# Forgetting attention on one core: the high and low parts of a head side by side in one product

## The chip, the cores and the metric

The kernel runs on one core of one Trainium2 chip. The metric is the device time of one execution in microseconds; a kernel's time is the median of its runs. Besides TensorE (matmuls, written PE in the profile), VectorE (DVE), ScalarE (ACT), GpSimd (POOL) and SyncE (SP, which here only issues transfers) work side by side, each through its own instructions in order, and wait for each other through semaphores.

## The reference

Two blocks of a network over 512 positions of 1024 features in fp32: a state-space layer with an MLP, forgetting attention with an MLP, and a second block of three mixers with an MLP. The change touches the forgetting attention alone, 16 heads of 64 features:

```python
def fox_attention(hn, wq, wo, k, v, cum_log_f):
    q = (hn @ wq) * (HEAD_DIM ** -0.5)
    ...
    def one_block(args):
        qb, fq, pq = args
        s = jnp.einsum('bhqd,bhkd->bhqk', qb, k).astype(jnp.float32)
        s = s + fq[..., None] - cum_log_f[:, :, None, :]
        mask = pq[:, None] >= pos_k[None, :]
        s = jnp.where(mask[None, None], s, -jnp.inf)
        p = jax.nn.softmax(s, axis=-1)
        return jnp.einsum('bhqk,bhkd->bhqd', p.astype(v.dtype), v)
    ...
    return o @ wo
```

## The kernel before, in words

**Products in three parts.** Every fp32 operand is split into a high part in the format float32r and a low part, the rounding error, also in float32r. A product is then three matmuls: high x high, high x low and low x high. ScalarE makes the high part by a copy, VectorE the low part by subtracting it from the source.

**A linear.** The weights come as slabs of 128 output features (128 x 1024), loaded by SyncE into four buffers. `split_hi` (ScalarE, line 779) and `split_lo` (VectorE, line 1146) make the parts of the slab two ahead; both belong to the slab that TensorE has just ended, because the buffer becomes free there (semaphore `slab_used`). `linear` (line 409) is 24 matmuls of 512 columns into one of two PSUM banks.

**The stage.** `fox_qkv` runs over 24 slabs, three for each pair of heads (values, queries, keys). Its order is written out by hand, pair by pair, on each engine, and a pair's attention is laid between the linears of the next pair:

- TensorE (lines 625 to 647): values' linear; transposes of the first head's probabilities (`causal_transposes`, line 574); scores of the second head (`fox_scores`, line 598); the first head's values product (`probs_out`, line 614); query linear; transposes for the second head; key linear; its values product; transposes of the next values (`values_turn`); scores of the next pair's first head.
- VectorE (lines 1456 to 1473): `fox_probs` scales the exponentials, `fox_value` reads the values' linear, `causal_lo` makes the low part of the transposed probabilities, `causal_max` the row maxima, `fox_out` the low part of a head's output, `fox_split` (line 1382) reads a query or key linear into the tile T, makes the two heads' low parts and then the low weights of a slab.
- ScalarE (lines 1000 to 1017): high weights, `causal_hi`, `causal_exps`, `fox_out` (high part of the output), `fox_hi` (high parts of queries or keys from T).

A head's 64 features take half of the 128 rows of a query or key tile. Four rows of the other half hold the cumulated forget sums and ones, so that the product adds them; the rest is zero. SyncE writes those rows for each head (line 380). The scores of a head are four blocks of 128 queries against 128, 256, 384 and 512 keys; each block takes the three products and one matmul that adds the mask. The values product takes four blocks of keys, three products each, into `TR[0]`; both heads' values are the 128 columns of the weights, and the 64 rows that belong to the head are read.

```python
                    nc.tensor.matmul(out, qh[rows, q], kh[rows, 0:n], start=True, stop=False)
                    nc.tensor.matmul(out, qh[rows, q], kl[rows, 0:n], start=False, stop=False)
                    nc.tensor.matmul(out, ql[rows, q], kh[rows, 0:n], start=False, stop=False)
```

`TR[0]` also takes the transposes, so those wait until the last head's output has been read (semaphore `x_ready`, counted up by VectorE's `fox_out`).

Of the kernel before, what the change touches and what calls it, by code (L numbers as in the profile page):

```python
# [26 lines left out]
P = 128  # L27
# [119 lines left out]
def two_blocks(nc, a):  # L147
# [23 lines left out]
    FVH, FVL = at("fox_vh", (P4 + 8) * KB, [2, TB, P], F32R), at("fox_vl", (P4 + 12) * KB, [2, TB, P], F32R)  # L171
    F_E = at("fox_e", (P4 + 16) * KB, [NE])
    F_PH, F_PL = at("fox_ph", (P4 + 21) * KB, [NE], F32R), at("fox_pl", (P4 + 26) * KB, [NE], F32R)
    FQH, FQL = at("fox_qh", 48 * KB, [2, L], F32R), at("fox_ql", 52 * KB, [2, L], F32R)
    FKH, FKL = at("fox_kh", 56 * KB, [2, L], F32R), at("fox_kl", 60 * KB, [2, L], F32R)
# [99 lines left out]
    with ctx:  # L275
# [36 lines left out]
        s_qk, s_vt = sem("fox_qk_ready"), sem("fox_v_ready")  # L312
        s_sc, s_mx, s_e, s_p = sem("scores_done"), sem("max_ready"), sem("exp_ready"), sem("probs_ready")
# [32 lines left out]
        def _(sp):  # L346
# [33 lines left out]
            def forget_rows(pair, par):  # L380
                h, f = 2 * pair + par, FROW[par]
                sp.wait_ge(s_sc, 3 * (h - 1))
                for r, (dst, src) in enumerate(((FQH, FPH), (FQH, FPL), (FKH, FNH), (FKH, FNL))):
                    sp.dma_start(dst[f + r:f + r + 1, par, :].bitcast(F32), src[h:h + 1, :].bitcast(F32)).then_inc(s_frow[par], 16)
# [21 lines left out]
        def _(pe):  # L406
# [155 lines left out]
            def causal_scores(qh, ql, kh, kl, rows):  # L562
                for qb in (q for bank in BANKS for q in bank):
                    n = (qb + 1) * P
                    out = CS[qb]
                    q = slice(qb * P, (qb + 1) * P)
                    nc.tensor.matmul(out, qh[rows, q], kh[rows, 0:n], start=True, stop=False)
                    nc.tensor.matmul(out, qh[rows, q], kl[rows, 0:n], start=False, stop=False)
                    nc.tensor.matmul(out, ql[rows, q], kh[rows, 0:n], start=False, stop=False)
# [28 lines left out]
            def fox_scores(h):  # L598
                pair, par = h // 2, h % 2
                pe.wait_ge(s_frow[par], 16 * 4 * (pair + 1))  # L600
                pe.wait_ge(s_qk, 4 * pair + 3 + par)
                causal_scores(FQH[:, par, :], FQL[:, par, :], FKH[:, par, :], FKL[:, par, :], slice(0, P))
# [11 lines left out]
            def probs_out(pair):  # L614

                pe.wait_ge(s_pl, c.up(s_pl))
                causal_values(TR[0], FVH[:, pair % 2], FVL[:, pair % 2], F_PH, F_PL, slice(0, P))
# [7 lines left out]
            for pair in range(HEADS // 2):  # L625
                more = pair + 1 < HEADS // 2
                nxt = qkv[3 * pair + 3:3 * pair + 6]
                if more:
                    linear(nxt[0], AH, AL)
                pe.wait_ge(s_x, X0 + 2 * pair)  # L630
                pe.wait_ge(s_vt, pair + 1)
                causal_transposes(F_E)
                pe.wait_ge(s_e, c.up(s_e, TB))
                fox_scores(2 * pair + 1)
                probs_out(pair)
                if more:
                    linear(nxt[1], XH, XL)
                pe.wait_ge(s_x, X0 + 2 * pair + 1)
                causal_transposes(F_E)
                if more:  # L640
                    linear(nxt[2], AH, AL)
                probs_out(pair)
# [133 lines left out]
        def _(act):  # L776
# [176 lines left out]
            def fox_hi(j, dst):  # L953

                act.wait_ge(s_evac, fox_slab(j).done())
                for par in range(2):
                    hi(dst[HALF[par], par, :], T[HALF[par], :])
# [7 lines left out]
            fox_hi(1, FQH)  # L965
            act.wait_ge(s_rows, 1)

            def forget_rows(par):
                f = FROW[par]
                for r, (dst, src) in enumerate(((FQH, FPH), (FQH, FPL), (FKH, FNH), (FKH, FNL))):  # L970

                    act.dma_start(dst[f + r:f + r + 1, par, :].bitcast(F32), src[par:par + 1, :].bitcast(F32)).then_inc(s_frow[par], 16)
# [13 lines left out]

            def fox_out(par, ch):
                rows = slice(HD * par, HD * par + HD)
                act.wait_ge(s_o, c.up(s_o))
                nc.scalar.activation(row(QH[rows], ch), TR[0][rows, :], ACT.Copy).then_inc(s_oh, 1)  # L990

            def fox_v_hi(par):
                act.wait_ge(s_tp, c.up(s_tp))
                hi(FVH[:, par].rearrange("p b d -> p (b d)"), TR[1][:])
            fox_hi(2, FKH)
# [4 lines left out]
            for pair in range(HEADS // 2):  # L1000
# [4 lines left out]
                causal_exps(F_E)  # L1005
                fox_out(0, pair)
                if more:
                    split_hi(fox_slab(j + 1))
                    fox_hi(j + 1, FQH)
                causal_hi(F_PH)  # L1010
                if more:
                    fox_hi(j + 2, FKH)
                    split_hi(fox_slab(j + 2))
                fox_out(1, pair)
# [119 lines left out]
        def _(dve):  # L1134
# [247 lines left out]
            def fox_split(j, scale, h, l):  # L1382

                sl = Slab(FIRST["fox_qkv"] + j, j, None, 0)
                dve.wait_ge(s_used, sl.done())
                dve.wait_ge(s_qk, c.now(s_qk))
                STT(out=T[:], in0=LIN[sl.at % 2][:], scalar=scale, in1=RB[:], op0=ALU.mult, op1=ALU.mult).then_inc(s_evac, 1)
                for par in range(2):
                    lo(l[HALF[par], par, :], T[HALF[par], :], h[HALF[par], par, :], s_qk)
                split_lo(sl)  # L1390
# [23 lines left out]
            fox_split(1, HD ** -0.5, FQH, FQL)  # L1414
# [8 lines left out]
            fox_split(2, 1.0, FKH, FKL)  # L1423
# [21 lines left out]

            def fox_out(par, ch):
                rows = slice(HD * par, HD * par + HD)
                dve.wait_ge(s_oh, c.up(s_oh))
                TT(row(QL[rows], ch), TR[0][rows, :], f32(row(QH[rows], ch)), ALU.subtract).then_inc(s_x, 1)
                c.up(s_x)  # L1450

            def fox_v_lo(par):
                lo(FVL[:, par].rearrange("p b d -> p (b d)"), TR[1][:], FVH[:, par].rearrange("p b d -> p (b d)"), s_vt)
            causal_max()
            fox_v_lo(0)
            for pair in range(HEADS // 2):
# [5 lines left out]
                causal_max()  # L1462
                fox_out(0, pair)
                fox_probs()
                if more:
                    fox_split(j + 1, HD ** -0.5, FQH, FQL)
                causal_lo(F_PH, F_PL)
                if more:
                    fox_split(j + 2, 1.0, FKH, FKL)
# [220 lines left out]
        def _(pool):  # L1690
# [73 lines left out]
            for t in (FQH, FQL, FKH, FKL):  # L1764
                after(g_.memset(t[:].bitcast(F32), 0.0))
            for par in range(2):
                for t in (FQH, FKH):
# [106 lines left out]
```

## Time and profile before

| | before |
|---|---|
| runs, us | 2511.22, 2519.74, 2520.47; median 2519.74 |
| profiled execution | 2511.2 us, its span 2509.5 us, mean granted clock 0.961 |
| busy in the span | PE 2350.9 us, DVE 1424.9, ACT 860.2, POOL 199.9 |
| pairs of heads | key splits on VectorE some 28.56 us apart |

A time row reads: start, duration, engine, line, operation, output <- input, shape, count of merged instructions, and in brackets how long the engine had stood idle and what released it. Durations of matmuls overlap, so for TensorE the distance from start to start counts. A row merged from several has the time from the first start to the last end.

### The profile page before, as it was taken

The page shows a single profiled execution, that of the slowest core. Times are in us where ns is not written, and L with a number is a line of the kernel's source. Part 1 is how long each engine was busy: PE and PEld are TensorE (multiplying, and loading weights), DVE is VectorE, ACT ScalarE, POOL GpSimd, SP SyncE. Part 2 cuts the span into 40 slices and gives each one's busy share as a digit, 9 for nine tenths or more (in the row PEclk, how much of TensorE's full clock was granted, in tenths as well). Part 3 has the DMA queues.
Part 4 walks back from the last instruction along what each step waited for, and adds up shares of the span by engine and source line. Part 5 has one row for each costly group of instructions (what it writes and reads, how often), then busy time and mean ns, then how long its engine had stood idle before and what let it go on. Part 6 is the DMA issues. An engine that isn't in the chain of part 4 may idle for free.

```text
span 2509.5 us, 30014 instructions
## 1 busy us (share of the span) xinstructions
PE 2350.9 (94%) x10838; PEld 1945.2 (78%) x10838; DVE 1424.9 (57%) x2002; ACT 860.2 (34%) x1284; POOL 199.9 (8%) x154
## 2 busy tenths in 40 slices
PE   3668999999899989999998999999998899999999
PEld 2557788888788877888886778887888688888887
DVE  7833564544867656544447748884446556654443
ACT  3113332222444433222243335544434333332221
POOL 6300300000300012000020000001000001200000
PEclk7757999999999989999999999999999999999999
DMA  2244223232211112223222221123224212323232
GB/s 112 30 78 119 92 93 101 92 101 92 86 60 54 58 42 93 100 93 100 96 97 68 76 67 59 59 68 101 94 99 135 67 60 92 99 94 100 93 101 84
DMA packets 77173, 213.71 MB, mean 85 GB/s; under 512 B 18320, under 2 KB 26768, under 8 KB 76688
## 3 DMA queue, kind: packets, MB, share of 16 engines
q1 hardware_dynamic: 66272, 203.05, 25.0%
q10 hardware_dynamic: 10800, 9.29, 1.5%
q8 instruction: 67, 1.10, 0.2%
q14 instruction: 34, 0.28, 0.0%
HBM read 203.78 MB, written 4.19 MB: 83 GB/s over the span
## 4 chain that ended last, share of the span: by engine, by line
PE 81%; DVE 7%; ACT 4%; POOL 2%; DMA 2%; issue 2%; ACTq 1%; SPq 0%; DVEq 0%; POOLq 0%
PE lin L422 24%; PE lin L423 24%; PE lin L424 24%; DVE w_lo L1151 2%; ACT w_hi L786 2%; DMA ssm_mt<-ssm_kp 1%; PE sc L488 1%; PE tr L582 1%; POOL ssm_cl L1736 1%; DVE t L1178 1%; POOL tmp_c L1735 1%; POOL ssm_cl L1734 1%; DVE acc L1179 1%; ACTq L336 1%; DVE t L1177 1%
## 5 line engine op out<-in xcount | busy, mean ns | idle before, releaser
L786 ACT ACTIVATE w_hi<-w_raw 128x1024 fp32r<-128x1024 f32 x369 | 390.9, 1060 | 1074.8 <-PE lin L424 1072.3
L422 PE MATMUL lin<-x_hi,w_hi 128*128 128x512 f32 x1472 | 594.1, 404 | 3.7 <-DVE w_lo L1151 1.9
L424 PE MATMUL lin<-x_hi,w_lo 128*128 128x512 f32 x1472 | 575.4, 391 | 0.0
L423 PE MATMUL lin<-x_lo,w_hi 128*128 128x512 f32 x1472 | 575.3, 391 | 0.0
L1151 DVE TENSOR_TENSOR w_lo<-w_raw,w_hi 128x1024 fp32r<-128x1024 f32 x369 | 470.5, 1275 | 145.9 <-ACT w_hi L786 145.5
L422 PEld LDWEIGHTS lin<-x_hi,w_hi 128*128 128x128 f32 x1472 | 278.2, 189 | 70.6 <-issue 8.9
L423 PEld LDWEIGHTS lin<-x_lo,w_hi 128*128 128x128 f32 x1472 | 278.2, 189 | 65.0 <-issue 9.4
L424 PEld LDWEIGHTS lin<-x_hi,w_lo 128*128 128x128 f32 x1472 | 277.8, 189 | 58.8
L422 PE MATMUL lin<-q_hi,w_hi 128*128 128x512 f32 x704 | 276.7, 393 | 7.1 <-DVE q_lo L1156 6.2
L424 PE MATMUL lin<-q_hi,w_lo 128*128 128x512 f32 x704 | 275.3, 391 | 0.0
L423 PE MATMUL lin<-q_lo,w_hi 128*128 128x512 f32 x704 | 275.3, 391 | 0.0
L1364 DVE TENSOR_TENSOR resid<-resid,lin 128x512 f32 (+1 forms) x96 | 66.1, 688 | 280.3 <-PE lin L424 279.8
L422 PE MATMUL lin<-a_hi,w_hi 128*128 128x512 f32 x520 | 204.0, 392 | 0.8 <-DVE a_lo L1156 0.8
L423 PE MATMUL lin<-a_lo,w_hi 128*128 128x512 f32 x520 | 202.5, 389 | 0.0
L424 PE MATMUL lin<-a_hi,w_lo 128*128 128x512 f32 x520 | 202.4, 389 | 0.0
L1354 DVE TENSOR_TENSOR t<-lin,rms 128x512 f32<-128x512 f32 x96 | 66.4, 691 | 211.2 <-PE lin L424 210.5
L422 PEld LDWEIGHTS lin<-q_hi,w_hi 128*128 128x128 f32 x704 | 133.3, 189 | 37.0 <-DVE q_lo L1156 8.3
L424 PEld LDWEIGHTS lin<-q_hi,w_lo 128*128 128x128 f32 x704 | 133.0, 189 | 28.0
L423 PEld LDWEIGHTS lin<-q_lo,w_hi 128*128 128x128 f32 x704 | 133.4, 190 | 27.2
L422 PEld LDWEIGHTS lin<-a_hi,w_hi 128*128 128x128 f32 x520 | 97.6, 188 | 21.3 <-DVE a_lo L1156 1.2
L424 PEld LDWEIGHTS lin<-a_hi,w_lo 128*128 128x128 f32 x520 | 97.6, 188 | 20.5
L423 PEld LDWEIGHTS lin<-a_lo,w_hi 128*128 128x128 f32 x520 | 97.7, 188 | 19.9 <-issue 0.2
(397 smaller groups left out, 2850.9 us busy)
## 6 DMA issues: line engine op xcount, KB each, us to landing
w_raw<-w SPq DMA_DIRECT2D x369, 512.0 KB, 3.3
ssm_u<-x_a SPq DMA_DIRECT2D x1, 2048.0 KB, 10.8
ssm_mt<-ssm_kp SPq DMA_DIRECT2D x32, 64.0 KB, 3.5
ssm_mt<-ssm_kp ACTq DMA_DIRECT2D x32, 64.0 KB, 2.7
resid<-x_b ACTq DMA_DIRECT2D x1, 2048.0 KB, 9.0
z_b<-z_scratch SPq DMA_DIRECT2D x4, 512.0 KB, 4.7
out<-resid SPq DMA_DIRECT2D x8, 256.0 KB, 2.0
z_scratch<-ssm_y SPq DMA_DIRECT2D x16, 64.0 KB, 2.3
```

The source lines that it names most:

```text
L336: eng.dma_start(MT[j * GC:(j + 1) * GC, b % 2, :, :], KP[0:GC, b % 2, :, j:j + CH, :].rearrange("p g j c -> p g (j c)")).then_inc(s_mt[b % ...
L422: nc.tensor.matmul(out, WH[:, b, w], xh[:, k, 0:cols], start=(k == 0), stop=False)
L423: nc.tensor.matmul(out, WH[:, b, w], xl[:, k, 0:cols], start=False, stop=False)
L424: last = nc.tensor.matmul(out, WL[:, b, w], xh[:, k, 0:cols], start=False, stop=(k == KC - 1))
L488: last = nc.tensor.matmul(SCP[0:GC, g * P:(g + 1) * P], B0[:, at_g, :], CL[:, at_g, :, :].rearrange("p j c -> p (j c)"), start=True, stop= ...
L582: last = nc.tensor.transpose(TR[bank][:, o:o + P], E[:, off:off + P], ident[:])
L786: nc.scalar.activation(WH[:, b, :], raw[:, r, :], ACT.Copy).then_inc(s_hi, 1)
L1151: TT(WL[:, b, :], raw[:, r, :], f32(WH[:, b, :]), ALU.subtract).then_inc(s_lo, 1)
L1177: after(STT(out=t, in0=y, scalar=-0.5, in1=y, op0=ALU.mult, op1=ALU.mult))
L1178: after(STT(out=t, in0=ms, scalar=eps, in1=t, op0=ALU.add, op1=ALU.mult))
L1354: TT(T[:], LIN[sl.at % 2][:], RB[:], ALU.mult).then_inc(s_evac, 1)
L1364: TT(row(R, n), row(R, n), LIN[sl.at % 2][:], ALU.add).then_inc(s_evac, 1)
```

## The change

The queries' and keys' tiles are laid out anew. FQA holds the high query part of a head in its half of the rows and the low part in the other half; FKA holds the high key part in both halves. One product of the two is high x high plus low x high. FQB and FKB hold the high queries and the low keys with the forget rows: the second product. So a score block has two products and the mask. ScalarE writes the two copies (the high queries into FQA, the high keys into FKA's other half), counted by the semaphore `fox_copies`, for which the scores and VectorE's next `fox_split` wait too.

The values of a head are one block of 128 columns, 64 high and 64 low. The product with the high probabilities gives the two partial outputs in the two halves of `TR[0]`; a second product, of the 64 high columns with the low probabilities, adds to the first half. To add the halves, ScalarE copies the lower half to SBUF (`fox_fold`), VectorE adds (`fox_sum`, into ACC), and only then ScalarE makes the high output (from ACC) and VectorE the low one. TensorE's transposes wait for `fox_sum` in place of `fox_out`.

```diff
             def fox_scores(h):
...
+                pe.wait_ge(s_dup, 4 * pair + 3 + par)
+                    nc.tensor.matmul(out, FQA[:, par, q], FKA[:, par, 0:n], start=True, stop=False)
+                    nc.tensor.matmul(out, FQB[:, par, q], FKB[:, par, 0:n], start=False, stop=False)
...
+            def probs_out(pair, par):
...
+                    v = FV[:, pair % 2, kb, par, :]
+                    if kb:
+                        nc.tensor.matmul(TR[0][0:HD, kb * P:L], v[:, 0:HD], F_PL[:, s], start=False, stop=False)
+                    last = nc.tensor.matmul(TR[0][:, kb * P:L], v, F_PH[:, s], start=(kb == 0), stop=(kb == TB - 1))
+                    if kb == 0:
+                        nc.tensor.matmul(TR[0][0:HD, :], v[:, 0:HD], F_PL[:, s], start=False, stop=False)
...
-                pe.wait_ge(s_x, X0 + 2 * pair)
+                pe.wait_ge(s_sum, 2 * pair)
...
+            def fox_k_hi(j):
+
+                act.wait_ge(s_evac, fox_slab(j).done())
+                for par in range(2):
+                    hi(FKA[HALF[par], par, :], T[HALF[par], :])
+                    nc.scalar.activation(FKA[HALF[1 - par], par, :], T[HALF[par], :], ACT.Copy).then_inc(s_dup, 1)
...
+            def fox_fold(par):
+
+                act.wait_ge(s_o, c.up(s_o))
+                nc.scalar.activation(FOLD[par][0:HD, :], TR[0][HD:P, :], ACT.Copy).then_inc(s_fold, 1)
...
                 causal_exps(F_E)
+                fox_fold(0)
+                if more:
+                    split_hi(fox_slab(j + 1))
                 fox_out(0, pair)
                 if more:
-                    split_hi(fox_slab(j + 1))
-                    fox_hi(j + 1, FQH)
+                    fox_q_hi(j + 1)
...
+            def fox_sum(par):
+
+                dve.wait_ge(s_fold, c.up(s_fold))
+                dve.wait_ge(s_x, c.now(s_x))
+                TT(ACC[HALF[par], :], TR[0][0:HD, :], FOLD[par][0:HD, :], ALU.add).then_inc(s_sum, 1)
...
-                fox_out(0, pair)
+                fox_sum(0)
                 fox_probs()
+                fox_out(0, pair)
                 if more:
-                    fox_split(j + 1, HD ** -0.5, FQH, FQL)
+                    fox_split(j + 1, HD ** -0.5, True)
...
+                fox_sum(1)
                 fox_out(1, pair)
```

ScalarE, from the first head's output to the key tile; q_hi<-tr is the high output before, sq<-tr the fold after, w_hi<-w_raw the high weights. Before:

```order
L990 ACTIVATE q_hi<-tr 64x512 [waits attn_out]
L786 ACTIVATE w_hi<-w_raw 128x1024 [waits slab_used,raw_full2]
L792 ACTIVATE fox_qh<-t 64x512 [waits slab_evac]
L792 ACTIVATE fox_qh<-t 64x512
L985 ACTIVATE fox_ph<-tr 128x512 [waits transposed]
```

And now:

```order
L1010 ACTIVATE sq<-tr 64x512 [waits attn_out]
L796 ACTIVATE w_hi<-w_raw 128x1024 [waits slab_used,raw_full2]
L1014 ACTIVATE q_hi<-acc 64x512 [waits fox_summed]
L802 ACTIVATE fox_qb<-t 64x512 [waits slab_evac]
L968 ACTIVATE fox_qa<-t 64x512
L802 ACTIVATE fox_qb<-t 64x512
L968 ACTIVATE fox_qa<-t 64x512
L1003 ACTIVATE fox_ph<-tr 128x512 [waits transposed]
```

The high output of the first head stood ahead of the high weights and stands behind them now, and the query tile takes four instructions where it took two.

VectorE, from the first head's output to the query split (t<-lin,rms), before:

```order
L1449 TENSOR_TENSOR q_lo<-tr,q_hi 64x512 [waits attn_hi]
L1441 RECIPROCAL rs<-sums 128x4 [waits exp_ready]
L1444 TENSOR_SCALAR fox_e<-fox_e,rs 128x512 [waits dve_step]
L1444 TENSOR_SCALAR fox_e<-fox_e,rs 128x384
L1444 TENSOR_SCALAR fox_e<-fox_e,rs 128x128
L1444 TENSOR_SCALAR fox_e<-fox_e,rs 128x256
L1387 SCALAR_TENSOR_TENSOR t<-lin,rms 128x512 [waits fox_qk_ready,slab_used]
```

And now:

```order
L1484 TENSOR_TENSOR acc<-tr,sq 64x512 [waits x_ready,fox_folded]
L1473 RECIPROCAL rs<-sums 128x4 [waits exp_ready]
L1476 TENSOR_SCALAR fox_e<-fox_e,rs 128x512 [waits dve_step]
L1476 TENSOR_SCALAR fox_e<-fox_e,rs 128x384
L1476 TENSOR_SCALAR fox_e<-fox_e,rs 128x128
L1476 TENSOR_SCALAR fox_e<-fox_e,rs 128x256
L1488 TENSOR_TENSOR q_lo<-acc,q_hi 64x512 [waits attn_hi]
L1415 SCALAR_TENSOR_TENSOR t<-lin,rms 128x512 [waits fox_copies,fox_qk_ready,slab_used]
```

The sum has taken the place of the low output, which moved behind the scalings, directly ahead of the query split, with its wait for ScalarE's high output.

VectorE, from the key split to the first maximum (mx<-sc), now:

```order
L1415 SCALAR_TENSOR_TENSOR t<-lin,rms 128x512 [waits fox_copies,fox_qk_ready,slab_used]
L1183 SCALAR_TENSOR_TENSOR fox_kb<-t,fox_ka 64x512 [waits h_ready] x2
L1178 TENSOR_TENSOR w_lo<-w_raw,w_hi 128x1024 [waits w_hi_done]
L1484 TENSOR_TENSOR acc<-tr,psq 64x512 [waits x_ready,fox_folded]
L1488 TENSOR_TENSOR q_lo<-acc,q_hi 64x512 [waits attn_hi]
L1461 TENSOR_REDUCE mx<-sc 128x1 [waits scores_done] x2
```

Before, one row stood between the low weights and the maximum, the low output; now there are the sum and then the low output.

## Rows read from the trace of the kernel before

**Rows 1.** The page: busy time by engine, and the chain's shares by engine.

```profile
PE 2350.9 (94%) x10838; PEld 1945.2 (78%) x10838; DVE 1424.9 (57%) x2002; ACT 860.2 (34%) x1284; POOL 199.9 (8%) x154
...
PE 81%; DVE 7%; ACT 4%; POOL 2%; DMA 2%; issue 2%; ACTq 1%; SPq 0%; DVEq 0%; POOLq 0%
```

**Rows 2.** Stretches: length, busy PE PEld DVE ACT POOL, clock, DMA share, GB/s.

```profile
800.00:830.00 30.00, 29.39 (x160) 25.36 (x159) 20.25 (x40) 14.12 (x32) 0.00 (x0) 1.00 0.21 68
890.00:915.00 25.00, 15.38 (x74) 14.04 (x74) 12.56 (x29) 9.23 (x26) 0.00 (x0) 0.74 0.06 21
```

**Rows 3.** Waits, 720 to 880 us: us in total, times, longest.

```profile
DVE t L1387 <- PE lin L424: 15.4, 10, 2.4
...
PE tr L593 <- DVE fox_pl L1436: 3.6, 6, 0.6
```

**Rows 4.** Time rows of TensorE, one pair of heads.

```profile
803.28 0.47 PE L567 MATMUL sc<-fox_kh,fox_qh 128*128 128x512 f32 x1
...
805.68 0.45 PE L422 MATMUL lin<-a_hi,w_hi 128*128 128x512 f32 x1
...
811.24 1.25 PE L582 MATMUL tr<-ident,fox_e 128*128 128x128 f32 x10
812.25 0.48 PE L567 MATMUL sc<-fox_kh,fox_qh 128*128 128x512 f32 x1
...
815.40 0.50 PE L593 MATMUL tr<-fox_ph,fox_vh 128*128 128x512 f32 x1 [0.61 <-DVE fox_pl L1436]
...
822.87 1.25 PE L582 MATMUL tr<-ident,fox_e 128*128 128x128 f32 x10
...
829.43 0.39 PE L593 MATMUL tr<-fox_ph,fox_vh 128*128 128x512 f32 x1
```

**Rows 5.** Time rows of VectorE, the same pair.

```profile
801.07 0.69 DVE L1387 SCALAR_TENSOR_TENSOR t<-lin,rms 128x512 f32<-128x512 f32 x1 [0.72 <-PE lin L424]
...
804.19 1.22 DVE L1151 TENSOR_TENSOR w_lo<-w_raw,w_hi 128x1024 fp32r<-128x1024 f32 x1 [0.33 <-ACT w_hi L786]
805.44 0.70 DVE L1449 TENSOR_TENSOR q_lo<-tr,q_hi 64x512 fp32r<-64x512 f32 x1
806.17 1.69 DVE L1429 TENSOR_REDUCE mx<-sc 128x1 f32<-128x512 f32 x4
...
810.37 1.27 DVE L1444 TENSOR_SCALAR fox_e<-fox_e,rs 128x512 f32<-128x512 f32 x4
811.56 0.68 DVE L1397 TENSOR_TENSOR t<-lin,rms 128x512 f32<-128x512 f32 x1
...
813.73 1.61 DVE L1436 TENSOR_TENSOR fox_pl<-tr,fox_ph 128x512 fp32r<-128x512 f32 x3
...
823.07 0.69 DVE L1387 SCALAR_TENSOR_TENSOR t<-lin,rms 128x512 f32<-128x512 f32 x1 [2.37 <-PE lin L424]
...
829.63 0.69 DVE L1387 SCALAR_TENSOR_TENSOR t<-lin,rms 128x512 f32<-128x512 f32 x1 [0.69 <-PE lin L424]
```

**Rows 6.** Time rows of ScalarE, from the key split on.

```profile
801.79 1.28 ACT L792 ACTIVATE fox_kh<-t 64x512 fp32r<-64x512 f32 x2 [3.62 <-DVE t L1387]
803.10 1.06 ACT L786 ACTIVATE w_hi<-w_raw 128x1024 fp32r<-128x1024 f32 x1
804.18 0.59 ACT L990 ACTIVATE q_hi<-tr 64x512 fp32r<-64x512 f32 x1
```

**Rows 7.** Two gaps of TensorE in later stages, and the stretches behind them.

```profile
1426.99 1.32 PE L665 MATMUL tr<-sq,ones 128*128 128x512 f32 x2 [2.26 <-ACT sq L1043]
...
1699.19 1.12 PE L711 MATMUL tr<-sq,ones 128*128 128x512 f32 x2 [2.85 <-ACT sq L1076]
...
1428.00:1430.00 2.00, 2.00 (x6) 1.50 (x5) 1.75 (x3) 1.04 (x2) 0.00 (x0) 0.50 0.00 0
1701.00:1703.00 2.00, 2.00 (x10) 1.63 (x10) 1.76 (x3) 0.14 (x1) 0.00 (x0) 1.00 0.00 0
```

**Rows 8.** TensorE's first transposes in the tail of the stage.

```profile
896.67 2.37 PE L582 MATMUL tr<-ident,fox_e 128*128 128x128 f32 x10 [5.18 <-DVE fox_e L1444]
```

More of the change, by code:

```diff
@@ L560, in prob_place, with causal_scores @@
                 return [(0, 0, 0), (1, 0, L), (2, 0, 2 * L), (1, 3 * P, L + 3 * P)][kb]
-            def causal_scores(qh, ql, kh, kl, rows):
+            def causal_scores(par):
                 for qb in (q for bank in BANKS for q in bank):
@@ L612, in _ @@
             qkv = [Slab(FIRST["fox_qkv"] + i, i, None, 0) for i in range(COUNT["fox_qkv"])]
-            def probs_out(pair):
+            def probs_out(pair, par):
                 pe.wait_ge(s_pl, c.up(s_pl))
-                causal_values(TR[0], FVH[:, pair % 2], FVL[:, pair % 2], F_PH, F_PL, slice(0, P))
+                for kb in range(TB):
+                    _, _, o = prob_place(kb)
+                    s = slice(o, o + L - kb * P)
+                    v = FV[:, pair % 2, kb, par, :]
[4 more added lines that the diff above has]
+                        nc.tensor.matmul(TR[0][0:HD, :], v[:, 0:HD], F_PL[:, s], start=False, stop=False)
+                last.then_inc(s_o, 1)
             X0 = c.now(s_x)
@@ L634, in _ @@
                 fox_scores(2 * pair + 1)
-                probs_out(pair)
+                probs_out(pair, 0)
                 if more:
                     linear(nxt[1], XH, XL)
-                pe.wait_ge(s_x, X0 + 2 * pair + 1)
+                pe.wait_ge(s_sum, 2 * pair + 1)
                 causal_transposes(F_E)
@@ L641, in _ @@
                     linear(nxt[2], AH, AL)
-                probs_out(pair)
+                probs_out(pair, 1)
                 pe.wait_ge(s_e, c.up(s_e, TB))
@@ L969, in forget_rows @@
                 f = FROW[par]
-                for r, (dst, src) in enumerate(((FQH, FPH), (FQH, FPL), (FKH, FNH), (FKH, FNL))):
+                for r, (dst, src) in enumerate(((FQB, FPH), (FQB, FPL), (FKB, FNH), (FKB, FNL))):
                     act.dma_start(dst[f + r:f + r + 1, par, :].bitcast(F32), src[par:par + 1, :].bitcast(F32)).then_inc(s_frow[par], 16)
@@ L1381, in _, with fox_split @@
             inv_rms(RB[:], AUX[:])
-            def fox_split(j, scale, h, l):
+            def fox_split(j, scale, query):
                 sl = Slab(FIRST["fox_qkv"] + j, j, None, 0)
@@ L1386, in fox_split @@
                 dve.wait_ge(s_qk, c.now(s_qk))
+                dve.wait_ge(s_dup, c.now(s_dup))
                 STT(out=T[:], in0=LIN[sl.at % 2][:], scalar=scale, in1=RB[:], op0=ALU.mult, op1=ALU.mult).then_inc(s_evac, 1)
                 for par in range(2):
-                    lo(l[HALF[par], par, :], T[HALF[par], :], h[HALF[par], par, :], s_qk)
+                    if query:
+                        lo(FQA[HALF[1 - par], par, :], T[HALF[par], :], FQB[HALF[par], par, :], s_qk)
+                    else:
+                        lo(FKB[HALF[par], par, :], T[HALF[par], :], FKA[HALF[par], par, :], s_qk)
+                c.up(s_dup, 2)
                 split_lo(sl)
@@ L1763, in residual_squares @@
                 pool.sem_inc(s_ss, 1)
-            for t in (FQH, FQL, FKH, FKL):
+            for t in (FQB, FKB):
                 after(g_.memset(t[:].bitcast(F32), 0.0))
             for par in range(2):
-                for t in (FQH, FKH):
+                for t in (FQB, FKB):
                     after(g_.memset(t[FROW[par]:FROW[par] + 4, par, :].bitcast(F32), 1.0))
```

49 lines of the change are left out of this document (25 added, 24 removed).

## The prediction

> **What bounds the kernel now.** I read the page's busy shares first, then the chain that ended last, then a table of stretches, then the waits and the time rows of one pair of heads. TensorE is busy 94% of the span and carries 81% of the chain [rows 1]. In the attention stage it looks the same: in 30 us of it TensorE is busy 29.39 us at a granted clock of 1.00, VectorE 20.25 and ScalarE 14.12 [rows 2]. So fewer products should help. But that share is an average, and what decides is how much room there is behind TensorE. The waits show it: from 720 to 880 us (some six pairs) TensorE waits 3.6 us for the low parts of the probabilities and for little else, while VectorE, in the ten rounds of its query and key split, waits for TensorE 15.4 us in all, 2.4 at most [rows 3]. The whole cover is 2.37 us before a query split and 0.69 before a key split [rows 5]. The change puts several steps of 0.6 to 1.1 us into those two places.
>
> I follow one pair from key split to key split on VectorE: 801.07 to 829.63, 28.56 us [rows 5]. On TensorE it holds three linears of 24 matmuls of 512 columns, two heads of scores and two of values [rows 4].
>
> **What it removes.** A linear takes 5.56 us (805.68 to 811.24), so one of its 24 products of 512 columns 0.23 [rows 4]. The removed products of a head have 512, 384, 256 and 128 columns, once in the scores and once in the values. Scaled by columns they are 0.23 x 1280 / 512 = 0.58 us, twice per head, 2.3 us per pair, 18.6 us for 16 heads. A 64-column weight block instead of 128 I cost at no gain: the columns streamed are the same. Two memsets less on GpSimd lie before the stage and are free, as GpSimd is idle here.
>
> **What it adds, and where.** I write the pair as six steps whose ends follow from one another, and price each after the change. A handover between engines is 0.03 us (w_hi ends 804.16, w_lo starts 804.19) [rows 5, 6].
>
> (a) Key split to the first maximum, before 806.17 - 801.07 = 5.10 us [rows 5]. Now ScalarE does four ops on the split tile instead of two (1.28 for two, so 2.56) [rows 6], and only then w_hi 1.06, VectorE's w_lo 1.22, the new sum 0.70 (as the 64x512 subtraction of [rows 5]), ScalarE's high part 0.59 [rows 6], VectorE's low part 0.70. With the split's 0.69 and six handovers: 7.70 us, **2.60 more**. The fold (0.59, a PSUM read like that of [rows 6]) runs under w_lo and is free. If w_lo left VectorE earlier, the fold would come due, at most 0.59. The maximum is queued behind the wait for the high part, and behind the maximum stand the exponentials, the values' split and the probabilities.
>
> (b) Maximum to probabilities: 4.20 us [rows 5], unchanged.
>
> (c) Probabilities to the values' product: before 815.40 - 810.37 = 5.03 [rows 4, 5]. Now the linear ends long before, w_hi has run, and VectorE alone sets it: 1.19 (four scalings to the next start) + 0.68 + 1.22 + 1.61 + 0.06 = 4.76, **0.27 less**.
>
> (d) Values' product to the end of the query linear: 822.87 - 815.40 = 7.47 [rows 4], **0.58 less**.
>
> (e) End of that linear to the query split: 823.07 - 822.87 = 0.20 [rows 4, 5]. Now VectorE has the low output queued ahead of the split, and the high output stands on ScalarE behind the next w_hi, which waits for this same linear. So 0.20 + 1.06 + 0.03 + 0.59 + 0.03 + 0.70 + 0.03 = 2.64, **2.44 more**, although the sum it needs is ready microseconds before.
>
> (f) Query split to key split: before 6.56, set by the key linear's end at 829.43 [rows 4, 5]. Now VectorE: 0.69 + 0.03, three of the four ScalarE ops 1.92 + 0.03, second low part 0.69 + 0.03, w_lo 1.22 + 0.03, low probabilities 1.61 + 0.03 = 6.28, **0.28 less**; it ends 2.64 + 6.28 = 8.92 us after the query linear, when TensorE has stood ready for the values for 8.92 - (829.43 - 822.87) = 2.4 us.
>
> The sum is 2.60 - 0.27 - 0.58 + 2.44 - 0.28 = **+3.9 us a pair**. TensorE has no say in it: it also stands still before the first transposes, which cannot start before 7.70 + 4.20 = 11.9 us after the key split, while the linear before them would end at about 2.1 + 2.40 - 0.58 + 5.56 = 9.5 (2.1 is 0.69 + 0.64 + 0.69 and handovers, when the scores may start; 2.40 is the scores block from 803.28 to 805.68, and 5.56 the linear after it [rows 4]).
>
> How full are these prices? After the four scalings (1.27) the next op starts 0.08 us before they end, but after the 64-row subtraction (0.70) the maximum starts 0.03 after it [rows 5]. The Trainium skill, page "VectorE: DVE Perf Modes", section "Two Vector instructions with no wait between them", says that an instruction whose input or output starts in another group of partitions than the one before starts only when all earlier ones have ended. By that, with the new ops crossing from one half of the rows to the other, the full +3.9 holds; with every handover overlapped by 0.08 in the six places it would be +3.4. I take **+3.7**, between the two rows' cases.
>
> **Sum.** The key split repeats 28.56 us apart in six full turns. 6 x 3.7 = 22.2. In the first pair there is no earlier output, so (a) is only 1.28 longer, which I estimate the 5.56 us linear covers; (c) to (f) leave -0.27 - 0.58 + 2.44 - 0.28 = +1.3. After the last scores no linear covers anything: (a) costs 2.60 in full, of which two to four removed blocks of 0.58 come back (the clock is at half there, 0.74 over the last 25 us [rows 2]): +1.0. Together +24.5.
>
> **The clock.** TensorE's two waits per pair of some 2.4 us each fall where gaps of before went either way. After a gap of 2.26 us the granted clock was 0.50 (its lower level, 1.2 GHz); after one of 2.85 it stayed at 1.00 [rows 7]. A half clock behind the first wait doubles transposes (1.01 us [rows 4]) and scores (2.40 - 0.58 = 1.82); starting some 0.5 us after the first scaling begins, they end 0.5 + 2 x 2.83 = 6.2 us after it, where the values could start at 4.76: 1.4 us lost. Behind the second wait it is covered by the next first wait. Seven pairs with nothing to all of it: 0 to 10; I take 3, nearer nothing, as the linear after the gap comes soon. Total **+27.5**.
>
> The other queues: SyncE's load of the next weights and the rows of forget sums wait on w_lo, which comes up to 2.6 us later; a load is used four slabs on, tens of microseconds, and the rows half a pair on, so both are hidden.
>
> The profiled execution took 2511.2 us, the lowest of the three runs (2511.22, 2519.74, 2520.47); the sum on it gives 2538.7. The median of before is 8.5 above that execution, and I cannot tell from one trace which level a median of after falls on, so I say **2540 us**.
>
> **Rivals.** 0.5% is 12.6 us, about what a measurement of this kernel can tell from no change.
>
> *TensorE stays the bound* (ends faster). The 94% and the 0.6 us of waits per pair speak for it; the covers of 0.7 and 2.4 us against 2.6 and 2.4 of new work speak against. It decides where (a) and (e) together fit under the linears, that is if ScalarE's copies and outputs take under half their rows' times. Then 18.6 us are saved: 2511.2 - 18.6 = 2493, with the higher runs 2501.
>
> *Only one of the two places binds.* If (a) is hidden by the linear before the transposes and only (e) shows, a pair costs 3.7 - 2.6 = 1.1 more: 6 x 1.1 + 2.3 = 9, 2520.
>
> *The clock falls in every pair.* The lower level after 2.26 us speaks for it, and the tail, where the transposes after a gap of 5.18 us took 2.37 us instead of 1.25 [rows 4, 7, 8]; the 2.85 us gap speaks against. Then 10 us in place of 3: 2547. The Trainium skill, page "TensorE: Matmul & The Clock Gate", section "HAM oscillation", tells of loops in which the wait of each turn brings the clock down, every time. By that rule the time would be this rival's.
>
> That the change does not do what it says can be left aside: the order shows two products per block.
>
> **Chances.** Forecast 0.60, clock in every pair 0.20, one place only 0.12, TensorE still the bound 0.08. The first two are slower, 0.80; the third is the same, 0.12; the last faster, 0.08. The range leaves out the last: from 2519, a little under the one place alone, to 2556 (2519.7 + 6 x 3.9 + 2.3 + 10, the full price with the clock in every pair, on the median).
>
> **What would show it.** In the profile after: key splits some 32 us apart; TensorE waiting about 2.5 us before the first transposes and again before the second values of each pair, its busy share in the stage under 85%; VectorE's query split starting about 2.6 us after the query linear, released by the low output, which waits for ScalarE's high output behind w_hi; the maximum 7.7 us after the key split. Wrong it is if TensorE's wait per pair stays under 1 us, or if the query split still starts 0.2 us after its linear.

## The result, and the profile after the change

The changed kernel takes 2543.93 us (median of 4 runs, 2538.72 to 2545.89) beside 2518.16 for the kernel before: ratio 1.0104, 95% interval 1.0078 to 1.0129, slower. The prediction of 2540 with its range and its likeliest case held. The profiled execution took 2538.72 us, its span is 2537.0.

The page's busy time by engine and its chain by engine, which answer to [rows 1]:

```profile
PE 2343.6 (92%) x10710; PEld 1932.9 (76%) x10710; DVE 1431.6 (56%) x2018; ACT 888.9 (35%) x1332; POOL 199.8 (8%) x152
...
PE 76%; DVE 9%; ACT 6%; issue 3%; POOL 2%; DMA 2%; ACTq 1%; SPq 0%; DVEq 0%; POOLq 0%
```

TensorE lost 128 matmuls and 7 us of busy time, and the program still became longer: five points of the chain left TensorE, two for VectorE, two for ScalarE, one for "issue". (The products removed are worth more than 7 us at full clock, 2.45 a pair by the controls below; part of what is left ran at the lower one, with a mean granted clock of 0.954 in place of 0.961.) The waits from 720 to 880 us (total, times, longest), beside [rows 3]:

```profile
DVE q_lo L1488 <- ACT q_hi L1014: 20.0, 10, 3.5
...
PE tr L624 <- DVE fox_pl L1468: 12.2, 8, 1.8
...
PE tr L582 <- DVE fox_e L1476: 11.1, 5, 3.0
```

TensorE, which waited 3.6 us there, now waits 23.3, and VectorE's low output stands 20.0 us for ScalarE's high output, where it was 10.1 before. One pair of heads on VectorE, key split to key split, beside [rows 5]:

```profile
780.29 0.68 DVE L1415 SCALAR_TENSOR_TENSOR t<-lin,rms 128x512 f32<-128x512 f32 x1
...
784.70 1.23 DVE L1178 TENSOR_TENSOR w_lo<-w_raw,w_hi 128x1024 fp32r<-128x1024 f32 x1 [1.04 <-ACT w_hi L796]
785.96 0.68 DVE L1484 TENSOR_TENSOR acc<-tr,psq 64x512 f32<-64x512 f32 x1
787.34 0.69 DVE L1488 TENSOR_TENSOR q_lo<-acc,q_hi 64x512 fp32r<-64x512 f32 x1 [0.69 <-ACT q_hi L1014]
788.06 1.68 DVE L1461 TENSOR_REDUCE mx<-sc 128x1 f32<-128x512 f32 x4
...
792.26 1.28 DVE L1476 TENSOR_SCALAR fox_e<-fox_e,rs 128x512 f32<-128x512 f32 x4
793.45 0.68 DVE L1429 TENSOR_TENSOR t<-lin,rms 128x512 f32<-128x512 f32 x1
794.05 1.21 DVE L1178 TENSOR_TENSOR w_lo<-w_raw,w_hi 128x1024 fp32r<-128x1024 f32 x1
795.18 1.61 DVE L1468 TENSOR_TENSOR fox_pl<-tr,fox_ph 128x512 fp32r<-128x512 f32 x3
...
800.22 0.68 DVE L1484 TENSOR_TENSOR acc<-tr,sq 64x512 f32<-64x512 f32 x1 [1.84 <-ACT sq L1010]
...
805.56 0.68 DVE L1488 TENSOR_TENSOR q_lo<-acc,q_hi 64x512 fp32r<-64x512 f32 x1 [3.26 <-ACT q_hi L1014]
806.17 0.68 DVE L1415 SCALAR_TENSOR_TENSOR t<-lin,rms 128x512 f32<-128x512 f32 x1
...
808.72 0.69 DVE L1183 SCALAR_TENSOR_TENSOR fox_qa<-t,fox_qb 64x512 fp32r<-64x512 f32 x1 [0.49 <-ACT fox_qb L802]
809.43 1.23 DVE L1178 TENSOR_TENSOR w_lo<-w_raw,w_hi 128x1024 fp32r<-128x1024 f32 x1
810.58 1.61 DVE L1468 TENSOR_TENSOR fox_pl<-tr,fox_ph 128x512 fp32r<-128x512 f32 x3
812.10 0.68 DVE L1415 SCALAR_TENSOR_TENSOR t<-lin,rms 128x512 f32<-128x512 f32 x1
```

ScalarE at the end of the query linear, beside [rows 6]:

```profile
803.95 1.06 ACT L796 ACTIVATE w_hi<-w_raw 128x1024 fp32r<-128x1024 f32 x1 [3.76 <-PE lin L425]
804.91 0.61 ACT L1014 ACTIVATE q_hi<-acc 64x512 fp32r<-64x512 f32 x1
806.88 0.63 ACT L802 ACTIVATE fox_qb<-t 64x512 fp32r<-64x512 f32 x1 [1.35 <-DVE t L1415]
807.41 0.61 ACT L968 ACTIVATE fox_qa<-t 64x512 fp32r<-64x512 f32 x1
808.05 0.63 ACT L802 ACTIVATE fox_qb<-t 64x512 fp32r<-64x512 f32 x1
808.59 0.61 ACT L968 ACTIVATE fox_qa<-t 64x512 fp32r<-64x512 f32 x1
```

The high output (q_hi) was queued behind high weights whose buffer the linear held, with the engine idle for 3.76 us; its input, the sum, had been ready since 800.90 (800.22 + 0.68), 4.0 us before it ran. TensorE in that pair, in the next one and in the tail, beside [rows 4] and [rows 8]:

```profile
792.89 1.28 PE L582 MATMUL tr<-ident,fox_e 128*128 128x128 f32 x10 [1.77 <-DVE fox_e L1476]
...
796.85 0.50 PE L624 MATMUL tr<-fox_ph,fox_v 128*128 128x512 f32 x1 [1.01 <-DVE fox_pl L1468]
...
803.69 1.25 PE L582 MATMUL tr<-ident,fox_e 128*128 128x128 f32 x10
...
812.24 0.49 PE L624 MATMUL tr<-fox_ph,fox_v 128*128 128x512 f32 x1 [1.83 <-DVE fox_pl L1468]
...
824.72 2.05 PE L582 MATMUL tr<-ident,fox_e 128*128 128x128 f32 x10 [2.98 <-DVE fox_e L1476]
...
920.99 2.36 PE L582 MATMUL tr<-ident,fox_e 128*128 128x128 f32 x10 [8.53 <-DVE fox_e L1476]
```

It waits before the first transposes and before the second values, as forecast, and where the clock is full also 1 us before the first values.

### The profile page after: what moved, and what is told of

The parts are those of the page before. It is cut to its first block, busy times and chain, and to the rows that moved or that the text cites. A ratio compares the mean times of both kernels' runs of the same rounds, so it can differ in the third digit from the quotient of the medians.

```text
span 2537.0 us, 29845 instructions
## 1 busy us (share of the span) xinstructions
PE 2343.6 (92%) x10710; PEld 1932.9 (76%) x10710; DVE 1431.6 (56%) x2018; ACT 888.9 (35%) x1332; POOL 199.8 (8%) x152
## 4 chain that ended last, share of the span: by engine, by line
PE 76%; DVE 9%; ACT 6%; issue 3%; POOL 2%; DMA 2%; ACTq 1%; SPq 0%; DVEq 0%; POOLq 0%
PE lin L423 23%; PE lin L424 23%; PE lin L425 23%; DVE w_lo L1178 2%; ACT w_hi L796 2%; DMA ssm_mt<-ssm_kp 1%; PE sc L489 1%; POOL ssm_cl L1778 1%; PE tr L582 1%; DVE t L1205 1%; ACT fox_e L997 1%; POOL tmp_c L1777 1%; POOL ssm_cl L1776 1%; DVE t L1204 1%; ACTq L337 1%
## 5 line engine op out<-in xcount | busy, mean ns | idle before, releaser
L424 PEld LDWEIGHTS lin<-q_lo,w_hi 128*128 128x128 f32 x704 | 133.6, 190 | 27.5
```

Of the source, the lines that this page charges most:

```text
L424: nc.tensor.matmul(out, WH[:, b, w], xl[:, k, 0:cols], start=False, stop=False)
```

## The experiments

The theory is that two places set the length of a pair, and that each is a place in a queue. In front of the maximum stand four copies, w_lo, the sum and both parts of the output; in front of the query split stands the low output, which waits for a high output queued behind w_hi. The rivals: the doubled or added work itself is the cost wherever it stands; or the products, the operands' layout or the clock are. Each ratio is against the kernel before on the same chip (2516.09, 2516.02 and 2516.42 us in the three batches, on which the changed kernel's ratio gives some 2542). "Pair" is the mean of six distances between key splits in the run's one trace.

| run | us | ratio, 95% interval | pair, us |
|---|---|---|---|
| kernel before | 2516 | 1 | 28.55 |
| changed kernel | 2543.93 | 1.0104 (1.0078 to 1.0129) | 32.02 |
| first output ahead of w_hi | 2535.72 | 1.0065 (1.0046 to 1.0085) | 30.85 |
| scores' half of the change | 2520.08 | 1.0023 (1.0009 to 1.0037) | 29.46 |
| values' half | 2524.73 | 1.0036 (1.0023 to 1.0048) | 30.08 |
| change, third products back | 2545.72 | 1.0118 (1.0101 to 1.0135) | 32.47 |
| second output late | 2533.78 | 1.0071 (1.0057 to 1.0085) | 31.00 |
| copies on GpSimd | 2531.85 | 1.0063 (1.0050 to 1.0077) | 30.37 |
| these three together | 2506.20 | 0.9965 (0.9950 to 0.9980) | 27.78 |
| and low weights late | 2503.86 | 0.9950 (0.9935 to 0.9965) | 26.66 |
| same order, ScalarE's copies | 2501.65 | 0.9949 (0.9935 to 0.9963) | 26.68 |
| before, low weights late | 2510.22 | 0.9981 (0.9971 to 0.9992) | 27.97 |
| GpSimd and order, third products back | 2507.22 | 0.9971 (0.9961 to 0.9981) | 27.91 |

**First output ahead of w_hi** (ScalarE):

```diff
                 fox_fold(0)
-                if more:
-                    split_hi(fox_slab(j + 1))
                 fox_out(0, pair)
                 if more:
+                    split_hi(fox_slab(j + 1))
                     fox_q_hi(j + 1)
```

> The changed kernel with one move on ScalarE: the first head's high output goes ahead of the next high weights instead of behind them. Theory (two queue places, steps a and e): the query split starts 0.2 us after its linear again, step (e) gives back 2.3 us, of which the key split keeps some 1.9 because VectorE then waits for the key linear; key splits 30.1 us apart instead of 32.0, time 2544 - 13 = 2531. Rival (work, not place: ScalarE and VectorE simply have more to do): nothing moves, 2544. Rival (clock): the wait before the first transposes stays, so it changes by under 3 us.

The query split is released by its linear again, and a pair at full clock takes 30.2 us. The total misses by 5 us: in three of the six pairs the clock fell onto the linear, and they last 30.9, 31.8 and 31.8 us, 3.9 more in all. Two pairs, first by TensorE's rows, then by stretches (length, busy PE, PEld, DVE, ACT, POOL, clock, DMA share, GB/s):

```profile
762.97 2.37 PE L582 MATMUL tr<-ident,fox_e 128*128 128x128 f32 x10 [3.04 <-DVE fox_e L1475]
...
794.77 1.28 PE L582 MATMUL tr<-ident,fox_e 128*128 128x128 f32 x10 [3.04 <-DVE fox_e L1475]
```

```profile
750.34:782.14 31.80, 28.34 (x137) 23.82 (x137) 20.80 (x39) 17.72 (x38) 0.00 (x0) 0.89 0.16 51
782.14:812.35 30.21, 25.75 (x137) 21.30 (x137) 20.71 (x40) 17.73 (x38) 0.00 (x0) 1.00 0.17 54
```

The same gap of 3.04 us, once with the lower clock behind it and once not: 1.6 us between the two pairs.

**Either half of the change alone**, the other half as in the kernel before. The scores' half keeps the old values product, the values' half the old scores:

```diff
-                for kb in range(TB):
...
+                causal_values(TR[0], FVH[:, pair % 2], FVL[:, pair % 2], F_PH, F_PL, slice(0, P))
```

```diff
-                    nc.tensor.matmul(out, FQA[:, par, q], FKA[:, par, 0:n], start=True, stop=False)
-                    nc.tensor.matmul(out, FQB[:, par, q], FKB[:, par, 0:n], start=False, stop=False)
+                    nc.tensor.matmul(out, qh[rows, q], kh[rows, 0:n], start=True, stop=False)
+                    nc.tensor.matmul(out, qh[rows, q], kl[rows, 0:n], start=False, stop=False)
+                    nc.tensor.matmul(out, ql[rows, q], kh[rows, 0:n], start=False, stop=False)
```

> The kernel before with the scores' half of the change alone: stacked queries and keys, two score products, the copies on ScalarE; values and outputs as before. Theory: only the copies (1.28 us) lengthen the step from the key split to the maximum, and about 0.7 us a pair is not covered: 6 us over before, 2524. If TensorE were the bound: 16 x 0.58 = 9 us under before, 2509. If the work counted wherever it stands: half of the loss, 13 over, 2531.

> The kernel before with the values' half alone: stacked values, two products, fold, sum and the outputs from the sum; queries and keys as before. Theory: step (e) in full (2.4 us), and 1.3 us more between key split and maximum which the linear mostly covers; 10 us over before, 2528. If TensorE were the bound: 9 under, 2509. If the parts simply add up to the whole: 26 less what the scores' half costs.

Both are slower than before, by 4 to 6 and by 9, so each half costs by itself. The values' half shows step (e) at once: 2.48 us from its second transposes (800.30) to its query split (802.78). Together they give 0.91 + 1.53 = 2.44 us a pair, under the whole's 3.47: what cover there was ([rows 5]) each half alone still used; that reading is argued, not run.

**Third products back** (each block multiplies its first operands once more ahead, the result is overwritten):

```diff
+                    nc.tensor.matmul(out, FQA[:, par, q], FKA[:, par, 0:n], start=True, stop=True)
                     nc.tensor.matmul(out, FQA[:, par, q], FKA[:, par, 0:n], start=True, stop=False)
```

> The changed kernel with the removed matmuls put back as repeats that the next one overwrites: a third product in each score block and in each values block, so TensorE has the work of before. Theory: the products' time counts only in step (d), the values ahead of the query linear, 0.58 us a pair, the rest vanishes in waits: 5 us over the changed kernel, 2549. If TensorE's work counted: 18.6 over, 2563. If nothing of it counted: 2544.

All of TensorE's saving given up costs 0.45 us a pair; beside the changed kernel's pairs at full clock (31.8 us) it is 0.65, near the 0.58 of step (d). The rest of the saved work had only become waiting.

**Second output late** (its values behind the exponentials and the maximum; VectorE likewise):

```diff
                 fox_fold(1)
-                fox_out(1, pair)
                 if more:
                     causal_exps(F_E)
                     fox_v_hi((pair + 1) % 2)
+                fox_out(1, pair)
```

> The changed kernel with the second head's output taken out from in front of the maximum: ScalarE does the exponentials and the values' high part first, VectorE the maximum ahead of the output's sum. Theory (the first of the two places is a queue place): the maximum comes the output's 0.70 + 0.59 + 0.70 us, less what the rest of the queue takes of it, earlier after the key split; about 1.4 us less a pair, so some 10 us under the changed kernel (about 2542 beside a kernel before of 2516), 2532. Rival (the first wait is made by the four copies alone, the output stands beside them): no change, 2542. Rival (the place of the query linear alone binds, and what is gained in front of it is waited out again there): no change too, but then the maximum comes earlier and the query split stands longer after the probabilities.

The total is 2 us over the theory's number. From key split to maximum it is 5.56 us in place of 7.77. Two of the six pairs last 32.1 us, four 30.5; VectorE's rows of one of each:

```profile
775.63 0.68 DVE L1488 TENSOR_TENSOR q_lo<-acc,q_hi 64x512 fp32r<-64x512 f32 x1 [4.87 <-ACT q_hi L1014]
...
806.08 0.69 DVE L1488 TENSOR_TENSOR q_lo<-acc,q_hi 64x512 fp32r<-64x512 f32 x1 [3.26 <-ACT q_hi L1014]
```

In the long pairs the clock fell before the query linear (0.69 from 764 to 768 us), and the queue place behind it waited 1.61 us longer; in the others it fell behind the second values (0.58 from 782 to 786) and cost nothing.

**Copies on GpSimd** (the two activations per tile removed from ScalarE, put into GpSimd's loop):

```diff
+                    for par in range(2):
+                        dst = FQA[HALF[par], par, :] if j % 3 == 1 else FKA[HALF[1 - par], par, :]
+                        g_.tensor_copy(dst, T[HALF[par], :]).then_inc(s_dup, 1)
```

> The changed kernel with the four copies of a pair (the 64-row halves doubled into the other operand) on GpSimd in place of ScalarE, nothing else moved. Theory: ScalarE's part between the key split and w_hi is 1.28 instead of 2.56 us, and the same between query split and key split; some 1.9 us less a pair if GpSimd takes about 1.0 us for a copy: 13 under the changed kernel, 2529. If GpSimd takes over 1.3 us for one, the scores wait for its copies and the gain shrinks to nothing or turns into a loss (two copies of 2 us: 2.8 us more a pair, above 2550). Rival (TensorE or the query place alone sets the pair): no change, 2542.

GpSimd's and VectorE's rows on two tiles: first the stage's first one, where the copies were over when the low parts began, then one in the middle of the stage, where they overlap:

```profile
686.86 1.28 POOL L1816 CAST fox_ka<-t 64x512 fp32r<-64x512 f32 x2 [6.96 <-DVE t L1413]
...
689.46 1.40 DVE L1181 SCALAR_TENSOR_TENSOR fox_kb<-t,fox_ka 64x512 fp32r<-64x512 f32 x2 [2.66 <-ACT fox_ka L802]
...
811.82 1.80 POOL L1816 CAST fox_ka<-t 64x512 fp32r<-64x512 f32 x2 [3.99 <-DVE t L1413]
...
812.46 1.71 DVE L1181 SCALAR_TENSOR_TENSOR fox_kb<-t,fox_ka 64x512 fp32r<-64x512 f32 x2 [0.70 <-ACT fox_ka L802]
```

Two copies take 1.80 us, 0.90 each and inside the bound of 1.3. But side by side both engines are slower than one after the other: the copies by 0.5 us (1.80 beside 1.28), the two low parts by 0.3 (1.71 beside 1.40). The low parts stand on the path from query split to key split, which became 5.79 us and not the 5.3 that half of ScalarE's saved 1.28 us would give. A pair lasts 30.37 us throughout, 1.44 less than the changed kernel's at full clock, where 1.9 were forecast.

**All three together**, and then with VectorE's low weights moved too:

```diff
                 if more:
-                    fox_value(j)
+                    fox_value(j, True)
                 causal_lo(F_PH, F_PL)
+                if more:
+                    split_lo(Slab(FIRST["fox_qkv"] + j, j, None, 0))
...
-                    fox_split(j + 2, 1.0, False)
+                    fox_split(j + 2, 1.0, False, True)
                     causal_max()
+                    split_lo(Slab(FIRST["fox_qkv"] + j + 2, j + 2, None, 0))
```

> The first head's output ahead of the next w_hi, the second head's output behind the next maximum, and the copies on GpSimd, all three. Theory: both places are cleared, the pair falls to about 27.3 us, below the 28.5 of the kernel before, because then the two products fewer per block count: 10 us under the kernel before, 2507. Rival (each of the three gives back only its own part, the rest sits elsewhere): the changed kernel less 6 + 10 + 13, 2513 at best. Rival (the removed products were never worth anything, the vector work is the bound at any order): 2516 or above.

> As the one with all three, and besides VectorE forms the low weights (w_lo) behind the maximum after a key split, and behind the low probabilities after a values' split. Theory: w_lo's 1.22 us stand in front of the maximum and of the values' product without being needed there; the pair falls to about 26.5 us, 16 under the kernel before, 2500; TensorE's waits in the stage fall to under 1 us a pair. Rival (w_lo is late for its linear and TensorE waits there instead): 2507 or above, with TensorE's waits before the linear.

The three alone gave back 6, 8 and 10 us (2542 less their times), together they gave back 36. That the whole is more than its parts, and under the kernel before, speaks against both rivals of the joint run. The likeliest reason is that alone each one's gain is partly waited out at the place that is left; that is argued, no run shows it by itself. With the low weights late a pair takes 26.66 us; TensorE's wait is 1.2 a pair and not under 1 (0.67 before the first values, 0.53 before the scores).

**The same order with the copies on ScalarE** (the query's two behind the high probabilities):

```diff
                 causal_hi(F_PH)
                 if more:
+                    fox_q_copies()
                     fox_k_hi(j + 2)
```

> The changed kernel with all four copies still on ScalarE, but the queues reordered: first head's output ahead of the next w_hi, second head's output behind the next maximum, the query's copies behind the high probabilities, and VectorE's low weights (w_lo) behind the maximum and behind the low probabilities. Theory (it was where the steps stand in the queues, not which engine does them): as good as with GpSimd's copies, some 15 us under the kernel before of 2516, 2501. Rival (ScalarE's 0.64 us copies themselves are the cost): the four of a pair stay in the way, half of what GpSimd's copies gave back is lost, 2510 or above.

As forecast, and level with GpSimd: it was the order. By its median this is the fastest kernel of the study, 0.5% under the kernel before. VectorE's rows at the two places:

```profile
795.80 0.69 DVE L1419 SCALAR_TENSOR_TENSOR t<-lin,rms 128x512 f32<-128x512 f32 x1 [0.70 <-PE lin L425]
...
799.23 1.69 DVE L1467 TENSOR_REDUCE mx<-sc 128x1 f32<-128x512 f32 x4
...
815.39 0.68 DVE L1494 TENSOR_TENSOR q_lo<-acc,q_hi 64x512 fp32r<-64x512 f32 x1
816.00 0.68 DVE L1419 SCALAR_TENSOR_TENSOR t<-lin,rms 128x512 f32<-128x512 f32 x1
...
822.48 0.69 DVE L1419 SCALAR_TENSOR_TENSOR t<-lin,rms 128x512 f32<-128x512 f32 x1 [0.70 <-PE lin L425]
```

Key split to maximum 3.43 us, and the key split waits for its linear once more.

**Two controls.** The kernel before with the low weights moved as in the joint run above (the lines whose names differ are shown here), and the kernel with GpSimd's copies and that order with the third products put back, by the edit shown under that name:

```diff
-                    fox_split(j + 2, 1.0, FKH, FKL)
+                    fox_split(j + 2, 1.0, FKH, FKL, True)
...
+                    split_lo(Slab(FIRST["fox_qkv"] + j + 2, j + 2, None, 0))
```

> A control: the kernel before, its three products kept, with VectorE's low weights (w_lo) moved behind the maximum and behind the low probabilities as in the reordered kernels. Theory: TensorE is the bound there and waits only 0.6 us a pair, so at most 4 us can come back: 2512 to 2516. Rival (the gain of the best kernels is the order and not the stacked products): 2504, as with the copies on GpSimd and the same order.

> The best kernel so far (copies on GpSimd, outputs and low weights reordered; 2504 beside a kernel before of 2516) with the removed products put back: each score and value block multiplies its first operands once more ahead, and that result is overwritten, so the output stays the same and TensorE does as much as before the change. Theory: with the queue places cleared the products count: 2.3 us a pair, of which the 1.2 us a pair that TensorE still stands idle may hide some; 9 to 18 over, 2513 to 2522. Rival (products count for nothing here too, as in the changed kernel where putting them back cost 3.5): 2508 or under.

One pair as a stretch, of the reordered kernel with ScalarE's copies, then of the two controls in that order:

```profile
795.80:822.48 26.68, 25.48 (x137) 21.46 (x136) 20.81 (x39) 18.03 (x38) 0.00 (x0) 1.00 0.19 58
```

```profile
800.13:828.10 27.97, 27.93 (x153) 24.14 (x152) 19.63 (x37) 14.14 (x32) 0.00 (x0) 1.00 0.17 54
```

```profile
803.94:831.84 27.90, 27.86 (x153) 23.81 (x152) 21.52 (x39) 15.63 (x34) 2.96 (x4) 1.00 0.19 59
```

Both controls keep TensorE busy all the time. The order alone brings the kernel before 6.2 us by the medians and 4.8 by the ratio, more than the 4 I allowed: 0.58 us in each of six pairs, and 1.25 in the tail that I had left out, where last key split to last values fell from 23.75 to 22.50. Its second output still stands in front of the maximum, but with TensorE at work for 27.93 of 27.97 us, no further reordering could shorten its pair by more than 0.04.

The products are 27.93 - 25.48 = 2.45 us of work a pair, of which 1.2 go into waits. What the stacking is worth in this order is 27.97 - 26.68 = 1.29 a pair, 8.6 us in the medians and 8.6 in the traces from the stage's first key split to its last values (222.9 beside 214.3).

The last control missed my 9 to 18 in its median and ended at its rival's number: I had counted eight pairs and up to the full 2.3. Its pair is still 1.25 us longer, some 7.5 us over six pairs, and from the first key split to the last values its trace takes 9.9 us more than the one without the third products (223.2 beside 213.3). So the products count in the stage; the medians, 3.4 to 5.6 apart, show less of it. The traced execution of the last control took 4.2 us more than its median; where that lies stays open.

## Why the prediction was right

The key splits of the changed kernel are 32.02 us apart, 3.47 more than before; I took 3.7. By the steps, in the pair of the rows above (780.29 to 812.10), where the clock was full before the first values:

| step | before | forecast | measured |
|---|---|---|---|
| (a) key split to maximum | 5.10 | 7.70 | 7.77 |
| (b) to probabilities | 4.20 | 4.20 | 4.20 |
| (c) to the values' product | 5.03 | 4.76 | 4.59 |
| (d) to the end of the query linear | 7.47 | 6.89 | 6.84 |
| (e) to the query split | 0.20 | 2.64 | 2.48 |
| (f) to the key split | 6.56 | 6.28 | 5.93 |
| sum | 28.56 | 32.47 | 31.81 |

**The places (a) and (e).** Both within 0.16 us, and the experiments moved each by its queue alone: the first output ahead of w_hi restored (e), the second output late took (a) to 5.56.

**The handovers.** The sum is 0.66 under the full price and under my lower bound of +3.4: +3.25. The bound was summed wrongly: each of its six handovers stood in the price with +0.03, so one that overlaps by 0.08 takes off 0.11, and six of them 0.66, not 0.5. On the new path seven overlap, five on VectorE (by 0.07 to 0.09) and two on ScalarE (by 0.10); in (a) none does. In the rows above the query split starts 0.07 us before the low output of 64 rows ahead of it ends; w_lo starts 0.02 after the last low query part, the maximum 0.03 after the second head's low output. The first low output lies in rows 0 to 63, where the split starts too; w_lo comes behind an instruction that reads in rows 64 to 127, the maximum behind one that writes there. The Trainium skill, page "VectorE: DVE Perf Modes", section "Two Vector instructions with no wait between them", holds an instruction back until all earlier ones have ended if its input or output starts in another group of partitions than the last one read from or written to the same memory. The trace agrees in these three places. The full price had treated every new op as crossing. On ScalarE the query's second copy starts 0.53 us after the first, the third 0.64 after the second, so (f)'s three copies took 1.84 (806.88 to 808.72) and not 1.95.

**TensorE's waits.** Before the first transposes 1.7 to 3.0 us (forecast 2.4), before the second values 1.83 (forecast 2.4; smaller by what (e) and (f) are). I had not forecast the 1 us before the first values: the scores end there before the low probabilities do. Over the whole pair TensorE is busy 27.20 of 31.81 us, 86%, where I had named under 85%.

**The clock** was mis-sized per event. It fell, as [rows 7] had left open. Stretches behind the first wait of the pair above and of the next one:

```profile
793.00:797.00 4.00, 2.99 (x23) 2.76 (x24) 4.00 (x9) 1.36 (x3) 0.00 (x0) 1.00 0.15 42
825.00:829.00 4.00, 4.00 (x21) 3.81 (x19) 3.66 (x8) 1.36 (x3) 0.00 (x0) 0.57 0.23 78
```

Three of six pairs show it there, and last 32.2 us in place of 31.8. So a fall costs 0.4, not 1.4: I had priced transposes and scores at the lower clock to their end, and the clock came back within the scores (0.63 from 827 to 829 us, 1.00 from 829 on), while TensorE had 1 us to spare before the first values. In the other three pairs the clock was down behind the second wait (0.59 from 780 to 784 us), where nothing waits. In total 1.2 us instead of 3. The Trainium skill, page "TensorE: Matmul & The Clock Gate", section "HAM oscillation", tells of a loop in which one wait for a DMA per turn brings the clock down every time. The trace agrees in that it fell once in each of the six pairs, though the waits here are for other engines and at most 3.0 us long; the rival's time did not follow, because a fall cost 0.4 us or nothing.

**The ends.** From the last key split to the last values 26.48 us in place of 23.75: 2.7 more where I had 1.0. The 2.60 of (a) came in full, the shorter scores gave back only 0.6 (from the low probabilities to the end of the maximum 3.21 us in place of 3.79), and the second transposes, behind 3.34 us of waiting, ran at the lower clock (2.03 us, before 1.28). The first pair became 1.2 us longer (forecast 1.3); its key split came 0.8 later, because the one ahead of it lay 0.3 earlier in this execution.

Summed on the profiled executions: 0.8 + 20.8 + 2.7 = 24.3 of the 27.5 measured; the other 3.1 lie behind the stage, where the change moves nothing and one execution differs from the next by as much: in the thirteen traces of this study that part lasts 1598 to 1605 us. The forecast's 27.5 is the same by luck: the pairs were 4.4 too dear (25.2 with the clock), the tail 1.7 and the rest 3.1 too cheap. By medians the change costs 25.8.

## What to carry to other kernels

Work taken from a full engine is a gain only if what it frees is waited for next; read that from the idle time in front of the steps that hand work back to the engine, not from its share of the span. When an edit adds small steps to other engines, ask what each stands behind in its queue: here an output whose input had been ready for 4 us stood behind a copy that waited for TensorE, and reordering the queues turned 1.0% slower into 0.5% faster. Then run the order on the old kernel too, to see which of the two the gain belongs to.

## What the runs showed of the hardware

- The granted clock after one and the same gap of TensorE of 3.0 us was 0.50 in some turns and 1.00 in others of one run (first output ahead of w_hi: 763 to 767 and 795 to 799 us), and it fell also in turns whose gaps were 0.77 and 1.83 us (second output late). What a fall costs hangs on what comes next: 0.7 to 1.6 us where it reached a linear on the path, 0.4 where scores with slack came next, nothing behind the second values.
- ScalarE, too, starts a copy before the one ahead has ended: 0.53 us from start to start where both have the same rows, 0.64 where the rows change half, for an op of 0.61 to 0.63.
- GpSimd and VectorE slow each other: GpSimd's two copies of 64 x 512 fp32 took 1.28 us alone and 1.80 beside VectorE's low parts, and these took 1.71 us in place of 1.40 (copies on GpSimd). One such copy takes ScalarE 0.63.
